# Pre-norm gains applied as per-partition columns on the way out of PSUM, in a hybrid decoder trunk

## The edit

The broadcast QG, the multiplication L361 and its semaphore go. All pre-norm weights are loaded once, as columns: `pre_cols` is 128 partitions by 64. TensorE transposes h, as soon as the half of h is there. XH and XL are written tile by tile, 128x128, with the gain as a per-partition scalar: four instructions in place of one on ScalarE and four in place of one on VectorE, and the semaphore is raised after the fourth. In `wide`, `middle` is called one product sooner for either half; in the first products of a stage the first half of row block 1 is transposed one product sooner, except after a ple stage.

```diff
@@ wide
-                    if c and middle is not None:
-                        middle(q)
+                    if (c, q) in ((0, 1), (1, 0)) and middle is not None:
+                        middle(c)
@@ updates
             for b in range(2):
                 update_h(dve, s, t, b)
-                if s + 1 < NS:
-                    normed(dve, s + 1, t, b)
-        def normed(dve, s, t, b):
-            h_ready(dve, s, t, b)
-            if (t, b) == (0, 0):
-                dve.wait_ge(sem("qg"), 16 * s)
-            dve.tensor_tensor(hn[:, t, half(b)], h[:, t, half(b)], QG[:, half(b)], ALU.mult)\
-               .then_inc(sem("hn_done"), 1)
@@ transpose_x
-                    pe.wait_ge(sem("hn_done"), 4 * (s - 1) + 2 * t + a_ + 1)
+                    h_ready(pe, s, t, a_)
...
-                                       (hn if s else h)[:, t, kt * P:(kt + 1) * P], ident[:, :])
+                                       h[:, t, kt * P:(kt + 1) * P], ident[:, :])
@@ x_high
+            if s == 1:
+                act.wait_ge(sem("pre_cols"), 16)
             for a_ in halves:
                 act.wait_ge(sem("x_tr"), 4 * s + 2 * t + a_ + 1)
-                act.activation(x_half(XH, t, a_), x_psum(s, t, a_), ACT.Copy).then_inc(sem("x_hi"), 1)
+                for q in range(4):
+                    kt = 4 * a_ + q
+                    ins = act.activation(XH[:, kt, tok(t)], PS[:, x_bank(s, t, a_), q * P:(q + 1) * P], ACT.Copy,
+                                         scale=x_gain(s, kt))
+                ins.then_inc(sem("x_hi"), 1)
@@ x_low
+            if s == 1:
+                dve.wait_ge(sem("pre_cols"), 16)
             for a_ in halves:
                 dve.wait_ge(sem("x_hi"), 4 * s + 2 * t + a_ + 1)
-                dve.tensor_tensor(x_half(XL, t, a_), x_psum(s, t, a_), x_half(XH, t, a_), ALU.subtract)\
-                   .then_inc(sem("x_lo"), 1)
+                for q in range(4):
+                    kt = 4 * a_ + q
+                    ins = dve.scalar_tensor_tensor(XL[:, kt, tok(t)], PS[:, x_bank(s, t, a_), q * P:(q + 1) * P],
+                                                   x_gain(s, kt), XH[:, kt, tok(t)], ALU.mult, ALU.subtract)
+                ins.then_inc(sem("x_lo"), 1)
@@ load_gains
-            if s + 1 < NS:
-                if s:
-                    pool.wait_ge(sem("hn_done"), 4 * s)
-                pool.dma_start(QG[:, :], a["pre_g"][s + 1, :].partition_broadcast(P)).then_inc(sem("qg"), 16)
+            if not s:
+                pool.dma_start(pre_cols[:, :], a["pre_g"]).then_inc(sem("pre_cols"), 16)
@@ ffn_start_pe
-                    if s and (j, t, q) == (lead, 0, 2):
+                    if s and (j, t, q) == (lead, 0, 2 if lead > 2 else 1):
                         transpose_x(pe, s, 1, (0,))
@@ mla_pe
-                    if (j, t, q) == (1, 0, 2):
+                    if (j, t, q) == (1, 0, 1):
                         transpose_x(pe, s, 1, (0,))
```

More of the change, by code:

```diff
@@ L87, in hybrid_trunk @@
         PG = place("PG", [P, D])
-        QG = place("QG", [P, D])
+        pre_cols = place("pre_cols", [P, NS * KT])
         hn_at = at[0]
@@ L133, in sem @@
             return sems[name]
-        for name in ("raw0", "raw1", "raw2", "raw3", "raw4", "w_hi", "w_lo", "w_used", "x_in00", "x_in01", "x_in10", "x_in11", "zeros", "consts", "pg", "qg", "qg_cols", "w_part0", "w_part1", "w_part2", "w_part3", "x_piece", "x_lo_piece", "w_part_hi", "w_lo_half",
-                     "out_done", "ple_done", "post_sq", "post_ms", "post_y", "post_rs", "h_new", "pre_sq", "pre_rs", "hn_done",
+        for name in ("raw0", "raw1", "raw2", "raw3", "raw4", "w_hi", "w_lo", "w_used", "x_in00", "x_in01", "x_in10", "x_in11", "zeros", "consts", "pg", "pre_cols", "qg_cols", "w_part0", "w_part1", "w_part2", "w_part3", "x_piece", "x_lo_piece", "w_part_hi", "w_lo_half",
+                     "out_done", "ple_done", "post_sq", "post_ms", "post_y", "post_rs", "h_new", "pre_sq", "pre_rs",
                      "x_tr", "x_hi", "x_lo", "gate", "silu", "up", "acted", "h_tr", "h_hi", "h_lo",
@@ L398, in x_half, with x_gain @@
             return tile[:, 4 * a_:4 * a_ + 4, tok(t)]
-        def x_psum(s, t, a_):
-            return PS[:, x_bank(s, t, a_), :].rearrange("p (k n) -> p k n", n=P)
+        def x_gain(s, kt):
+            return pre_cols[:, s * KT + kt:s * KT + kt + 1]
         def x_high(act, s, t, halves=(0, 1)):
+            if s == 1:
+                act.wait_ge(sem("pre_cols"), 16)
             for a_ in halves:
                 act.wait_ge(sem("x_tr"), 4 * s + 2 * t + a_ + 1)
-                act.activation(x_half(XH, t, a_), x_psum(s, t, a_), ACT.Copy).then_inc(sem("x_hi"), 1)
+                for q in range(4):
[3 more added lines that the diff above has]
+                ins.then_inc(sem("x_hi"), 1)
         def x_low(dve, s, t, halves=(0, 1)):
+            if s == 1:
+                dve.wait_ge(sem("pre_cols"), 16)
             for a_ in halves:
                 dve.wait_ge(sem("x_hi"), 4 * s + 2 * t + a_ + 1)
-                dve.tensor_tensor(x_half(XL, t, a_), x_psum(s, t, a_), x_half(XH, t, a_), ALU.subtract)\
-                   .then_inc(sem("x_lo"), 1)
+                for q in range(4):
[3 more added lines that the diff above has]
+                ins.then_inc(sem("x_lo"), 1)
         def first_x_high(act, t, a_, quarters=range(4)):
@@ L2601 @@
         "stream": stream_of(STAGES, w),
-        "pre_g": gains_of(STAGES, w, "pre"),
+        "pre_g": gains_of(STAGES, w, "pre").reshape(len(STAGES) * KT, P).T,
         "pre_g0": gains_of(STAGES, w, "pre")[0].reshape(KT, P).T,
```

## What the kernel has to compute

```python
def rmsnorm(x, g):
    y = x * rsqrt(mean(x * x, axis=-1) + 1e-6)
    return y * g
# every sub-layer; factor is 0.5 for a SwiGLU block, else 1
h = h + factor * rmsnorm(sublayer(rmsnorm(h, pre_g)), post_g)
```

## Where the time went without the edit

| | before |
|---|---|
| device time, median of 3 runs (lowest to highest) | 1106.6 us (1106.44 to 1106.68) |
| the profiled execution: its own time, its span | 1107.31 us, 1104.7 us |
| TensorE (PE) busy | 1096.1 us, 99% |
| VectorE (DVE) busy | 815.0 us, 74% |
| ScalarE (ACT) busy | 568.8 us, 51% |
| GpSimd (POOL) busy | 83.5 us, 8% |
| granted TensorE clock, mean over the span | 1.0 |
| QG loads: count, size, median to landing | 7, 512 KB, 7.4 us |
| one product at the end of the first stage (start of one L188 matmul to the next: 189.52 to 190.20 us) | 0.68 us |

### Its profile

How to read it: one execution, slowest core, us unless ns; L and a number is a source line. 1 busy time by engine, 2 the same in 40 slices (tenths; PEclk the granted TensorE clock), 3 DMA queues, 4 the chain that set the end, 5 groups by cost and what they waited for, 6 DMA issues and landing times.

```text
span 1104.7 us, 14117 instructions
## 1 busy us (share of the span) xinstructions
PE 1096.1 (99%) x5716; PEld 933.7 (85%) x5716; DVE 815.0 (74%) x1078; ACT 568.8 (51%) x703; POOL 83.5 (8%) x138
## 2 busy tenths in 40 slices
PE   9999999999999999999999999999999999999997
PEld 6888888888888888888888888888898888888886
DVE  5787777588997677667776867767876667776785
ACT  7534434568464554444565544346785555444443
POOL 3200000201110200000013000001200020000011
PEclk9999999999999999999999999999999999999999
DMA  8755555645544555555556555554533365555551
GB/s 338 241 190 191 190 191 186 251 171 188 191 172 152 210 219 191 190 190 191 184 196 214 214 190 191 190 190 158 224 115 99 104 242 188 192 190 194 190 175 57
DMA packets 31599, 208.35 MB, mean 189 GB/s; under 512 B 3760, under 2 KB 3808, under 8 KB 8112
## 3 DMA queue, kind: packets, MB, share of 16 engines
q1 hardware_dynamic: 27792, 193.48, 49.1%
q0 software_dynamic: 3600, 13.46, 3.5%
q10 hardware_dynamic: 144, 0.52, 0.1%
HBM read 206.39 MB, written 1.06 MB: 188 GB/s over the span
## 4 chain that ended last, share of the span: by engine, by line
PE 95%; DVE 2%; issue 1%; DMA 1%; ACT 0%; POOL 0%; POOLq 0%; DVEq 0%
PE PS L771 24%; PE PS L186 17%; PE PS L188 17%; PE PS L187 17%; PE PS L768 12%; PE PS L383 1%; PE PS L2000 1%; DMA raw<-stream 1%; DVE WL L168 1%; PE PS L2021 1%; PE PS L1286 1%; PE PS L2002 1%; PE PS L2011 0%; PE PS L1273 0%; PE PS L1292 0%
## 5 line engine op out<-in xcount | busy, mean ns | idle before, releaser
L168 DVE TENSOR_TENSOR WL<-raw,WH 128x2048 fp32r<-128x2048 f32 x180 | 411.3, 2290 | 160.5 <-ACT WH L161 160.4
L161 ACT ACTIVATE WH<-raw 128x2048 fp32r<-128x2048 f32 x180 | 342.8, 1908 | 84.0 <-DMA raw<-stream 83.7
L771 PE MATMUL PS<-X,WH 128*128 128x512 f32 x1152 | 276.0, 391 | 0.0
L771 PEld LDWEIGHTS PS<-X,WH 128*128 128x128 f32 x1152 | 213.1, 188 | 42.2
L874 ACT ACTIVATE sgb<-sgb 128x256 f32<-128x256 f32 x72 | 30.0, 417 | 262.3 <-DVE sgb L870 262.3
L768 PEld LDWEIGHTS PS<-X,WL 128*128 128x128 f32 x1152 | 143.5, 192 | 3.1
L768 PE MATMUL PS<-X,WL 128*128 128x256 f32 x1152 | 144.5, 283 | 0.0
L186 PE MATMUL PS<-WH,X 128*128 128x512 f32 (+2 forms) x356 | 138.9, 390 | 0.0
L188 PE MATMUL PS<-WL,X 128*128 128x512 f32 (+2 forms) x356 | 136.7, 384 | 0.0
L187 PE MATMUL PS<-WH,X 128*128 128x512 f32 (+2 forms) x356 | 136.6, 384 | 0.0
L186 PE MATMUL PS<-WH,BH 128*128 128x512 f32 x288 | 113.2, 393 | 0.0
(11 more groups left out here) (291 smaller groups left out, 1319.1 us busy)
## 6 DMA issues: line engine op xcount, KB each, us to landing
raw<-stream SPq DMA_DIRECT2D x181, 1024.0 KB, 4.8
PG<-post_g POOLq DMA_DIRECT2D x8, 512.0 KB, 6.7
QG<-pre_g POOLq DMA_DIRECT2D x7, 512.0 KB, 7.4
Eg<-acs_rows POOLq DMA_DIRECT2D x2, 1024.0 KB, 7.3
raw<-stream SPq DMA_DIRECT2D x3, 512.0 KB, 7.0
h<-x SPq DMA_DIRECT2D x4, 256.0 KB, 5.3
out<-h SPq DMA_DIRECT2D x4, 256.0 KB, 2.0
raw<-stream ACTq DMA_DIRECT2D x1, 512.0 KB, 4.5
```

Of the source, the lines that this page charges most:

```text
L161: act.activation(WH[:, n % RING, :], raw[:, n % RING, :], ACT.Copy).then_inc(sem("w_hi"), 1)
L168: dve.tensor_tensor(WL[:, n % RING, :], raw[:, n % RING, :], WH[:, n % RING, :], ALU.subtract).then_inc(sem("w_lo"), 1)
L771: ins = pe.matmul(PS[:, bank, :], wh[:, kt, cols], X[:, kt, :, :].rearrange("p a n -> p (a n)"), start=opens, stop=closes, skip_group_chec ...
```

## Expected

The prediction took TensorE, busy for 99% of the span, to bound the kernel. Its sum was 1106.6 - 1.2 (waits for hn) + 1.8 (waits for x) = 1107.2 us, range 1104.6 to 1110.0 us.

## On the chip

New time over old: 1.0058, so slower.

| | before | after |
|---|---|---|
| device time, median of 4 runs (lowest to highest) | 1106.52 us (1106.39 to 1106.68) | 1113.47 us (1112.68 to 1114.41) |
| the profiled execution: its own time, its span | 1107.31 us, 1104.7 us | 1112.68 us, 1110.8 us |
| ScalarE busy | 568.8 us | 583.2 us |
| VectorE busy | 815.0 us | 807.2 us |

The change makes the kernel slower: the ratio of the two is 1.0058, 95% interval 1.0045 to 1.0070. TensorE stays at 99%, and it waits more.

What follows compares the result with a forecast made beforehand.

Steps and rivals of the forecast that it cites:

- TensorE alone sets the time: Whole kernel: TensorE is busy for 99% of the span, so the change gains or loses only through TensorE's waits.
- 1.2 us come back where the transposes waited for hn: Transposes' weight loads waited 1.7 us for hn in five places; the second half's waits should go, gaining 1.2 us.
- the way gets 0.98 us longer per half: Transposes to first product reading x: 0.60 us ScalarE and 0.69 us VectorE become 1.14 and 1.13 us, 0.98 us more.
- only 0.2 to 0.4 us of this show at a stage change, 1.8 us in all: Five stage changes without a following ple stage: one or two waits each of 0.2 or 0.4 us, about 1.8 us.
- 0.1 us of slack: Before the change, L411 ended at 192.38 us and the first product reading X loaded weights at 192.49 us.
- the five stage changes that it counted: Stage changes left after excluding those where a ple stage follows, each with one or two waits for x.
- the full 0.98 us may show there: After a ple stage the transposes do not move, so the whole 0.98 us of longer way may show.
- hides the way: Where a ple stage follows, its projection comes first and was claimed to hide the wait for x.
- VectorE's sum is even and so indifferent: VectorE, per row block: two L361 go and two times 0.44 us come, so its sum stays even.
- sooner transposes make up for part of the longer way, 0.68 us: Transposes come one product, 0.68 us, sooner, so x is ready only some 0.3 us later.
- The slower end: 0.98 us less 0.1 us slack at both row blocks of five stage changes, some 4 us after the gain: 1110.5 us.
- the missing QG loads shorten nothing: QG loads feed only VectorE, so their absence was claimed to shorten nothing.

## Review

### Why the prediction was wrong

The main cause: the gain column makes every one of the 224 tile instructions longer, by 86 ns on ScalarE (286 to 372 ns) and by 60 ns on VectorE (283 to 343 ns), and the way from the transposes to the first product of a stage, on which TensorE waits, holds eight of them in a row. With a constant in place of the column, and nothing else changed, the kernel took 1108.05 us; with the column it took 1113.47 us. That is 5.4 us of the 6.95 us by which the changed kernel is slower than the kernel before. The Trainium skill (ScalarE: Activation LUTs, section "What ACT_TABLE_LOAD costs") says that each per-partition pointer operand of an ACTIVATE adds about 93 ns over a constant; the 86 ns agree.

The splitting into four is the smaller part. With plain tiles, h turned and the transposes sooner, the kernel took 1107.75 us; with one instruction of 512 columns per half it took 1106.44 us, that is 1.3 us less, and no different from the kernel before. What it costs depends on the rest: in the kernel before, with its multiplication and the old places of the transposes, splitting alone cost 3.2 us (1109.89 against 1106.69 us).

The parts of the prediction one by one:

- That TensorE alone sets the time, and that the change counts only through its waits: right. The two spans differ by 6.1 us, and the waits of the weight loads for x, a split weight and h by about as much.
- That 1.2 us come back where the transposes waited for hn: right in kind, the size is at the edge of what is measured. These waits fell from 1.7 to 0.9 us. With h turned, but x taken out in whole halves and the transposes at their old places, the kernel took 1105.94 us, 0.7 us less than the kernel before beside it (interval from 0 to 2 us); with the sooner places as well it took 1106.44 us, which is no different from the kernel before.
- That the way gets 0.98 us longer per half: right; four tiles took 1.14 and 1.13 us where whole halves had taken 0.60 and 0.69 us.
- That only 0.2 to 0.4 us of this show at a stage change, 1.8 us in all: **this is the step that failed.** It worked out one wait, at the change into the hyb stage, from 0.98 us of longer way, 0.68 us of sooner transposes and 0.1 us of slack, and took it for all the waits of the five stage changes that it counted. What the runs showed instead is about four times as much: 1105.94 us with x in whole halves and the transposes at their old places, 1113.47 us with tiles, column and sooner transposes, 7.5 us. Where the transposes moved and ScalarE was free, the size was right: the first product on x waited 0.43 us into the hyb stage, 0.38 us out of it and 0.36 us out of the mla stage. Three things were overlooked. First, not all transposes move. In the hyb stage those of row block 1 stay where they were (what is said ahead of the prediction about the first products of a stage leaves the hyb stage out), and there the product waited 0.93 us. At the change out of the ple stage none moves; the prediction said that the full 0.98 us may show there, but put no more than 0.2 to 0.4 us a wait into its sum, and about 1.5 us were lost. Second, sooner transposes help only if ScalarE is free: into the mla stage its list has a square ahead of x, which waits for a product that the sooner transposes push back. It held x until 765.93 us, so that the weight load behind it stood still for 1.64 us, where it had waited 0.20 us in the kernel before. Third, the first ple stage hides the way only in part: its first product on row block 1, which waits for the last half of x, stood still for 0.38 us, and the stage lost some 0.5 us.
- That VectorE's sum is even and so indifferent: the sum is (it fell from 815.0 to 807.2 us), its place is not. The work went from ahead of the transposes, where TensorE still had products to do, to behind them, where TensorE soon has none; and a weight split behind it in VectorE's list came late, for which TensorE waited 0.79 us.
- That sooner transposes make up for part of the longer way, 0.68 us: right in sum, wrong into the mla stage. With the transposes at the old places the changed kernel took 1117.58 us, 4.1 us more; but into the mla stage its first product on x waited less there, 1.20 us against 1.64 us. With whole halves the sooner places are worth nothing (1106.44 against 1105.94 us).
- The slower end was described as the longer way showing in full at both row blocks of five stage changes. Its terms, worked out, are 10 times 0.88 us less 1.2 us, which is 7.6 us and 1114.2 us; the text put 1110.5 us beside them. That slip made the range too narrow at its upper end. That 1114.2 us lies near the measured 1113.47 us is in part luck: the way did not show alike everywhere, but with some 0.4 us at some places and 0.8 to 1.6 us at others.

What is left open: how the 5.4 us divide between ScalarE and VectorE, since the column was taken from both at once. And 3.2 us of the added waits carry no releaser in the profile; that they are waits for x is inferred from the longest one, whose matmul shows XL as its releaser, and from the waits of this kind shrinking from 4.5 to 2.4 us with the constant. That the missing QG loads shorten nothing was not tested by itself.

### What to carry to other kernels

An operation that is dropped ahead of a hand-over and folded into the instructions behind it is not free because the busy times balance: count it where the bottleneck engine waits. A whole-tile pass that uses a broadcast copy (0.69 us here, with products still running beside it) can be cheaper than a per-partition operand that comes with small tiles on the way that ends the wait. Before setting a sooner start against a longer way, look up for every stage whether the start really moves, and what stands ahead of it in the next engine's list.

### What the runs showed of the hardware

A per-partition scalar cost time in each instruction that a constant did not: 86 ns on a 128x128 ScalarE copy and 60 ns on a 128x128 VectorE instruction out of PSUM. Other sizes were not compared. The two-step operation itself cost nothing: with a constant, VectorE's multiply and subtract took 283 ns, as the plain subtraction did. Four plain tiles in a row took 0.79 us on ScalarE and 0.89 us on VectorE, about 0.2 us more than the 0.60 and 0.69 us of one instruction over the same 512 columns.
